# A hybrid decoder layer on eight cores: loading the first weights in parts, and SwiGLU formed in rows before the transposes

## The chip, the cores and the metric

One Trainium2 chip (trn2), eight cores, one program on each. Every core computes 64 of the 512 output rows and shares nothing with the others while it runs, except the memory it reads from. The metric is the time on the device of the slowest core, in microseconds.

## The reference

One decoder layer and a final norm, all in float32, for x of 512 x 1024. The input projection feeds four groups of heads (a mixture of dilated windows, a block-sparse choice, a sliding window with sinks, and attention with a forget gate); their outputs are normed by group and projected back, and a SwiGLU block of inner width 2816 follows.

```python
h = rmsnorm(x, norm1_g[l])
qa, ka, va, qb, kb, vb, qc, kc, vc, qd, kd, vd, fd = jnp.split(h @ w_in[l], offsets, axis=-1)
...  # o_a, o_b, o_c, o_d: attention of the four groups
mix = jnp.concatenate([from_heads(o_a), from_heads(o_b), from_heads(o_c), from_heads(o_d)], axis=-1)
x = x + group_rmsnorm(mix, mix_norm_g[l]) @ w_out[l]
h = rmsnorm(x, norm2_g[l])
x = x + (jax.nn.silu(h @ w_gate[l]) * (h @ w_up[l])) @ w_down[l]
return rmsnorm(x, final_g)
```

## The kernel before

**Pieces and slots.** The host lays all weights out as 100 pieces of mostly 128 x 1024 numbers (512 KB), in the order in which they are used: keys and values of group D, its queries, the other groups, eight output pieces ("out"), 48 gate/up pieces ("gu": six chunks of 512 inner columns, the last of 256, times eight slices of 128 inputs), 22 down pieces. SyncE (SP) issues nearly all loads in that order (`load`, L826). A piece goes into a slot of SBUF; there are 40 slots, of which the first 21 are there from the start and the rest appear as x, the split weights, a bias buffer and the values are done with. SP waits ahead of a load until the slot is free. Within its queue order nothing overtakes.

**Products.** Keys and values are needed for all 512 positions and are computed in three products of rounded halves: ScalarE copies a piece to its high part (`split`, L938; the first two pieces in halves, L943), VectorE subtracts to get the low part (`low_part`, L801; L1075 for the first two), and TensorE forms high x high, low x high and high x low (`first_keys` L1256 to L1259 for the first two key pieces; `thrice` L1231 to L1233 after that). x itself is split the same way, tile by tile (L949, L1080). Everything that concerns only the core's own 64 rows is plain float32 and runs as two products side by side, one for each half of the columns, on the two 64-column halves of the array (`own_rows`, L1238 and L1239).

**Order.** `plan()` writes one list of events, and each engine walks through it and does its own share of every event, in that order. So the order of work on an engine is that of the list, and an engine that waits in one event holds all its later ones.

**The opening.** SP loads the first half of key piece 0, the vectors, x tiles 0 to 3, the other half, x tiles 4 to 7, key piece 1 in halves, then value pieces 2 and 3 (with small tables between). ScalarE's queue loads one row of the mask ("future") and the final gain's row. TensorE runs four products on zeros (`WARM_UP`), spreads the two rows over 128 partitions by products with a row of ones (L1220, L1222), from which VectorE copies the mask (L1066) and the gain (L1084). Then `first_keys` takes all of piece 0 and after it all of piece 1. Two products of the bias table follow (L1345), the first value tile (L1231 and on), the sums of squares of x (L1269), and the other value tiles between the steps of the first norm. SP also stores the bias rows to HBM (L854): it waits for them there, after the loads of pieces 4 to 7.

**The end of attention.** Heads run in eight pairs; scores, exponentials, transposes ("turn"), products with the values, the norm of a group (`norm_mix`), its transposes (`turn_mix`) and the output products (`out`) are interleaved by hand. The two halves of the output (256 columns each) are added to x on VectorE (`keep_y`), transposed (`turn_y`, L1431) for SwiGLU, and put back into PSUM by a product with the identity (`add_y`, L1410), on which the down products accumulate.

**SwiGLU.** For a chunk, partitions 0 to 63 of a bank hold the gate columns and 64 to 127 the up columns. VectorE scales the 512 columns by the norm's root (L1190), TensorE makes four transposes (`turn_gu`, L1456; after the second piece of the next chunk), ScalarE takes silu of the gate halves (L1048), VectorE multiplies (L1196). The last two down pieces are taken by halves of the output, so that ScalarE can square the first half (L1052) beside the products of the second; then come the fold (L1474), mean, root, scaling (L1207, L1058) and stores (L792).

Of the kernel before, what the change touches and what calls it, by code (L numbers as in the profile page):

```python
# [24 lines left out]
P = 128  # L25
CORES = 8
SEQ = 512
# [30 lines left out]
WARM_UP = 4  # L58
# [51 lines left out]


# [39 lines left out]
def plan():  # L151
# [115 lines left out]
    for p, half, tiles in ((0, 0, (0, 1, 2, 3)), (0, 1, (4, 5, 6, 7)), (1, 0, ()), (1, 1, ())):  # L267
        step("split_first", p, half)
# [4 lines left out]
    step("keep_gain")  # L273
# [80 lines left out]
    turn_mix(GROUP_C)  # L354
    scores(GROUP_B)
    for s in AFTER_SCORES:
        free(s, ("scores",))
    exp(6)
# [21 lines left out]
    for half in range(2):  # L380
        for n in (6, 7):
            out(n, half)
        step("keep_y", half)
    step("turn_y", 0)
    step("add_y", 0)

    for c in range(CHUNKS):
        for i, part in enumerate(TURNED_TILES):
# [6 lines left out]
            if (c, i) == (0, 1):  # L395
                step("turn_y", 1)
                step("add_y", 1)
                step("square_y")
            elif (c, i) == (0, 4):
                step("norm_y")  # L400
# [76 lines left out]
def hybrid_layer(nc, x_turned, x_own, weights, vectors, consts, rel_bias, onehot, band_add, future, final_gain, out):  # L477
# [7 lines left out]
    with ExitStack() as ctx:  # L485
# [38 lines left out]
        gain_rows = sb("gain_rows", [P, SEQ])  # L524
# [12 lines left out]
        def flat(t, parts, width):  # L537
# [6 lines left out]
                                                       for i in range(2)]  # L544
# [5 lines left out]
        gain_row, future_row, ones_row = flat(keys, 1, D_MODEL), keys[0:1, 2, :], q_rows[0:1, :]  # L550

        z = keys[:, 1, :]
        x_rows = keys[:, 2, :]
        z_gained = x_rows
        y = keys[:, 3, :]
        bias_flat = flat(bias, P, 6 * SEQ)
# [3 lines left out]
        gu_rows = (flat(q_turned, P, SEQ), rstd_row)  # L560
        x_own_turned = h2
        unread_z = [mix[:, 0:HALF], mix[:, HALF:]]
        silu = probs[:, 1, 0:GU // P * OWN].rearrange("p (b t) -> p b t", t=OWN)
# [12 lines left out]
        first_landed = [[sem(f"first_landed{p}_{half}") for half in range(2)] for p in range(2)]  # L576
# [17 lines left out]
        row_landed = sem("row_landed")  # L594
        rows_spread = sem("rows_spread")
        future_kept = sem("future_kept")
        gain_kept = sem("gain_kept")
# [53 lines left out]
        down_done = sem("down_done")  # L651
        z_squared = sem("z_squared")
# [90 lines left out]
        def gate_bank(c):  # L743

            return ps[:, TURN + c % 2, 0:2 * OWN * (gu_width(c) // P)].rearrange("p (b s t) -> p b s t", s=2, t=OWN)
# [17 lines left out]

        def spread_bank(row):

            return ps[:, TURN + 1 if row == 0 else PROJ_BANKS[2], :]
# [28 lines left out]
        def first_half(half):  # L795
            return slice(half * NK * P // 2, (half + 1) * NK * P // 2)
# [10 lines left out]
        def _(sp):  # L807
# [20 lines left out]
            def load_first(p, half):  # L828
                cols = first_half(half)
                sp.dma_start(raw_piece(p)[:, cols], weights_of(p)[:, cols]).then_inc(first_landed[p][half], 16)  # L830
# [33 lines left out]
        def _(pool):  # L864
# [11 lines left out]
            pool.memset(ones_row, 1.0).then_inc(zeros_ready, 1)  # L876
            pool.memset(zeros, 0.0).then_inc(zeros_ready, 1)
            pool.memset(as_f32(decay[:]), 0.0).then_inc(zeros_ready, 1)
            for e in EVENTS:
                if e[0] == "sum_squares":  # L880
                    pool.wait_ge(x_lo, NK)
                    pool.tensor_tensor(x_own_turned[:], as_f32(h[:, NT - 1, :, 0, OWN:]), as_f32(h[:, NT - 1, :, 1, OWN:]),
                                       ALU.add).then_inc(x_own_kept, 1)
                elif e[0] == "mean_squares":
# [11 lines left out]
                elif e[0] == "mask_bias":  # L896
                    pool.wait_ge(future_kept, 1)
# [30 lines left out]
        def _(act):  # L928
            act.dma_start(future_row, bass.AP(tensor=future.tensor, offset=0, ap=[[SEQ, 1], [1, SEQ]])).then_inc(row_landed, 16)
            act.dma_start(gain_row, bass.AP(tensor=final_gain.tensor, offset=0, ap=[[D_MODEL, 1], [1, D_MODEL]])).then_inc(row_landed, 16)  # L930
            for e in EVENTS:
# [7 lines left out]
                elif e[0] == "split_first":  # L939
                    _, p, half = e  # L940
                    cols = first_half(half)
                    act.wait_ge(first_landed[p][half], 16)
                    act.activation(w_hi[:, p, cols], raw_piece(p)[:, cols], ACT.Copy)\  # L943
                        .then_inc(first_hi[p] if half == 0 else split_hi[p], 1)
# [75 lines left out]
                elif e[0] == "load_x_rows":  # L1020
                    act.wait_ge(scores_ready, 5)
                    for side in range(2):
                        act.dma_start(x_rows[side_rows(side), :], x_own[:, side * SEQ:(side + 1) * SEQ]).then_inc(x_rows_landed, 16)
                elif e[0] == "drain_mix":
# [17 lines left out]
                elif e[0] == "gate":  # L1042
                    c = e[1]
                    act.wait_ge(gu_turned, c + 1)
                    if c >= 1:
                        act.wait_ge(hidden_ready, c)
                    blocks = gu_width(c) // P
# [507 lines left out]
```

## Time and profile before

| | us |
|---|---|
| median of three runs | 216.47 |
| lowest and highest of the three | 195.99, 216.78 |
| the profiled execution's own time | 196.18 |
| its span on the slowest core (core 6) | 194.4 |
| spans of the eight cores | 193.4 to 194.4 |
| TensorE busy / VectorE / ScalarE / GpSimd | 186.5 / 56.0 / 61.2 / 41.3 |
| moved from HBM | 54.42 MB, mean 280 GB/s |

The span runs from the first to the last instruction of one core; the execution's own time is 1.8 us more. PE is TensorE's products, PEld its weight loads, DVE VectorE, ACT ScalarE, POOL GpSimd, SP SyncE; a "q" behind a name is the engine's queue that issues transfers. Busy times of pipelined products overlap, and their ends are modelled; the distance of their starts tells more.

### The profile page before, as it was taken

What the parts mean: (1) busy time and instruction counts of PE and PEld (TensorE: products, weight loads), DVE (VectorE), ACT (ScalarE), POOL (GpSimd) and SP (SyncE); (2) the same over time, 40 slices, a digit from 0 to 9 for tenths busy, and PEclk for the clock granted to TensorE, in tenths of its full rate; (3) what the DMA queues carried; (4) which work ended last, traced back from release to release, by engine and by line L of the source; (5) the groups of instructions that cost most, each with busy time, mean ns of one, the idle gap of its engine ahead of it and who ended that gap; (6) DMA issues with size and microseconds to landing.
All of it is one profiled execution on the core that took longest, in us unless ns stands there. A gap on an engine that the chain in (4) does not pass through costs nothing.

```text
span 194.4 us, 3399 instructions; the slowest of 8 cores (193.4 to 194.4 us)
## 1 busy us (share of the span) xinstructions
PE 186.5 (96%) x1358; PEld 126.5 (65%) x1358; DVE 56.0 (29%) x109; ACT 61.2 (31%) x130; POOL 41.3 (21%) x62
## 2 busy tenths in 40 slices
PE   7998999999999999999999999999999999999990
PEld 3276669989886999788879786533333333666660
DVE  0299340246995300601232411101021020200001
ACT  3486821358224615210256574240000000000011
POOL 3002000999999840100000111001000000000001
PEclk9969999999999999999999999999999999999999
DMA  4999969999999995395999999999999999999702
GB/s 93 288 312 297 328 179 274 303 249 298 316 343 344 346 338 174 111 292 169 269 310 308 294 375 325 312 332 362 328 311 336 336 314 318 343 355 334 228 3 54
DMA packets 17636, 54.42 MB, mean 280 GB/s; under 512 B 2710, under 2 KB 3130, under 8 KB 17620
## 3 DMA queue, kind: packets, MB, share of 16 engines
q1 hardware_dynamic: 16480, 52.96, 85.4%
q0 software_dynamic: 816, 0.84, 1.9%
q10 hardware_dynamic: 324, 0.40, 0.8%
q8 instruction: 11, 0.18, 0.4%
q14 instruction: 5, 0.04, 0.1%
HBM read 53.90 MB, written 0.29 MB: 279 GB/s over the span
## 4 chain that ended last, share of the span: by engine, by line
PE 57%; issue 30%; DMA 4%; SPq 3%; DVE 1%; POOL 1%; ACT 1%; POOLq 0%; ACTq 0%
PE ps L1231 12%; PE ps L1233 11%; PE ps L1232 11%; PE ps L1238 9%; DMA raw<-in_weights 4%; SPq L833 2%; PE ps L1361 2%; PE ps L1389 2%; PE ps L1376 2%; PE ps L1256 1%; PE ps L1257 1%; PE ps L1259 1%; PE ps L1269 1%; DVE w_lo L1075 1%; PE ps L1404 1%
## 5 line engine op out<-in xcount | busy, mean ns | idle before, releaser
L1239 PE MATMUL ps<-raw,h 128*64 128x128 f32 (+2 forms) x120 | 30.6, 400 | 0.0
L1238 PE MATMUL ps<-raw,h 128*64 128x128 f32 (+2 forms) x120 | 30.5, 400 | 0.0
L1231 PE MATMUL ps<-w_hi,h 128*128 128x256 f32 (+1 forms) x96 | 28.2, 294 | 0.0
L1232 PE MATMUL ps<-w_lo,h 128*128 128x256 f32 (+1 forms) x96 | 27.0, 281 | 0.0
L1233 PE MATMUL ps<-w_hi,h 128*128 128x256 f32 (+1 forms) x96 | 27.0, 281 | 0.0
L1238 PEld LDWEIGHTS ps<-raw,h 128*64 128x64 f32 x120 | 14.1, 137 | 12.6 <-issue 11.4
L801 DVE TENSOR_TENSOR w_lo<-raw,w_hi 128x1024 fp32r<-128x1024 f32 (+1 forms) x12 | 16.0, 1347 | 19.7 <-ACT w_hi L938 19.7
L1231 PEld LDWEIGHTS ps<-w_hi,h 128*128 128x128 f32 x96 | 18.1, 189 | 2.4 <-issue 2.2
L1232 PEld LDWEIGHTS ps<-w_lo,h 128*128 128x128 f32 x96 | 18.2, 189 | 0.0
L1233 PEld LDWEIGHTS ps<-w_hi,h 128*128 128x128 f32 x96 | 18.1, 189 | 0.0
L1231 PE MATMUL ps<-h,w_hi 128*128 128x512 f32 (+1 forms) x48 | 17.6, 366 | 0.0
L1233 PE MATMUL ps<-h,w_lo 128*128 128x512 f32 (+1 forms) x48 | 17.2, 357 | 0.0
L1232 PE MATMUL ps<-h,w_hi 128*128 128x512 f32 (+1 forms) x48 | 17.1, 357 | 0.0
L938 ACT ACTIVATE w_hi<-raw 128x1024 fp32r<-128x1024 f32 (+1 forms) x12 | 12.4, 1054 | 11.6 <-PE ps L1233 9.1
L1048 ACT ACTIVATE probs<-ps 128x256 f32<-128x256 f32 (+1 forms) x6 | 2.2, 366 | 41.9 <-PE ps L1456 41.9
L1239 PEld LDWEIGHTS ps<-raw,h 128*64 128x64 f32 x120 | 14.1, 137 | 0.0
L925 POOL TENSOR_TENSOR z_rstd<-z_mean,minus_half 128x1 f32<-128x1 f32 x1 | 0.6, 551 | 57.3 <-DVE z_mean L1205 57.3
L918 POOL TENSOR_TENSOR g_rstd<-g_mean,minus_half 128x1 f32<-128x1 f32 x4 | 2.2, 554 | 47.6 <-DVE g_mean L1161 47.6
L911 POOL COPY bias<-bias 32x480 f32<-32x480 f32 (+1 forms) x12 | 10.5, 876 | 1.5 <-POOL bias L914 0.5
L1231 PEld LDWEIGHTS ps<-h,w_hi 128*128 128x128 f32 x48 | 9.1, 189 | 1.5 <-issue 0.2
L1233 PEld LDWEIGHTS ps<-h,w_lo 128*128 128x128 f32 x48 | 9.1, 189 | 1.4
L968 ACT ACTIVATE vals<-ps,rstd 128x256 f32<-128x256 f32 (+1 forms) x12 | 5.5, 477 | 14.2 <-PE ps L1233 14.2
(178 smaller groups left out, 357.9 us busy)
## 6 DMA issues: line engine op xcount, KB each, us to landing
raw<-in_weights SPq DMA_DIRECT2D x53, 512.0 KB, 16.9
tile_slots<-in_weights SPq DMA_DIRECT2D x16, 512.0 KB, 13.0
split_slots<-in_weights SPq DMA_DIRECT2D x15, 512.0 KB, 13.3
raw<-in_weights SPq DMA_DIRECT2D x11, 256.0 KB, 14.8
raw<-in_x_turned SPq DMA_DIRECT2D x8, 256.0 KB, 6.8
raw<-in_weights SPq DMA_DIRECT2D x2, 520.0 KB, 9.6
bias<-in_weights SPq DMA_DIRECT2D x2, 512.0 KB, 12.8
vals<-in_weights SPq DMA_DIRECT2D x2, 512.0 KB, 15.5
```

What stands on the lines that cost most here:

```text
L801: eng.tensor_tensor(w_lo[:, at % SPLIT, 0:WIDTHS[p]], raw_piece(p), as_f32(w_hi[:, at % SPLIT, 0:WIDTHS[p]]), ALU.subtract).then_inc(split ...
L833: sp.dma_start(x_raw[k], x_turned[k]).then_inc(x_landed[k], 16)
L911: pool.tensor_copy(band[seat + BAND:seat + OWN, 0:w - BAND], band[seat:seat + BAND, BAND:])\
L938: act.activation(w_hi[:, at % SPLIT, 0:WIDTHS[p]], raw_piece(p), ACT.Copy).then_inc(split_hi[at % SPLIT], 1)
L968: v = act.activation(vals[:, full(g) % 2, t, 0:cols], bank_of(what)[:, 0:cols], ACT.Copy, scale=rstd[:, t:t + 1])
L1231: pe.matmul(bank, a[0], b[0], start=first, stop=False)
L1232: pe.matmul(bank, a[0], b[1], start=False, stop=False)
L1233: return pe.matmul(bank, a[1], b[0], start=False, stop=last)
L1238: pe.matmul(bank[side_rows(0), :], rows, low, start=start, stop=stop)
L1239: return pe.matmul(bank[side_rows(1), :], rows, high, start=start, stop=stop)
L1361: mm = pe.matmul(bank[side_rows(seat_of(n, side)), :], q_turned[side_rows(side), n, :], k[side_rows(side), :], start=True, stop=g != GROUP_D)
L1376: mm = pe.transpose(ps[:, TURN + n % 2, ks], probs[:, n % 3, ks], ident)
```

## The change

It has two parts that share the event list.

*The opening.* Pieces 0 and 1 are loaded and split in three parts each (2, 2 and 4 of their 8 slices, `FIRST_PARTS`), interleaved with the x tiles (`FIRST_LOADS`), and `first_keys` takes slice k of both pieces before slice k + 1 of either. The two rows are no longer spread by products: the mask comes by a broadcast load of 256 KB on SP after piece 6, the gain by two broadcast loads of 128 KB on ScalarE's queue after chunk 2 (`load_gain`). The vectors move from SP's queue to ScalarE's. Six warm-up products instead of four. SP no longer waits for the bias rows; GpSimd waits and stores them. The gates' products with the identity become transposes.

*Waits.* `scores(GROUP_B)` comes before `turn_mix(GROUP_C)`; the output halves are dealt differently between `values(6)` and `values(7)`; `turn_y(0)` comes between two output products, and the second `keep_y` after them.

*SwiGLU.* A chunk's bank holds gate and up of the same inner column on one partition (the low half of the inner columns on partitions 0 to 63, the high half on 64 to 127). ScalarE takes silu of the gate columns with the root as its scale, VectorE multiplies by up and the root, and only the product is transposed: two transposes instead of four, then a copy. `add_y` is gone: the down products start their own sum, and VectorE adds y to it at the end, before the squares.

The diff, cut to its core:

```diff
-WARM_UP = 4
+WARM_UP = 6
...
+FIRST_PARTS = ((0, 2), (2, 4), (4, 8))
+FIRST_LOADS = ((0, 0, (0,)), (1, 0, (1,)), (0, 1, ()), (1, 1, (2, 3)), (0, 2, ()), (1, 2, (4, 5, 6, 7)))
...
-    turn_mix(GROUP_C)
     scores(GROUP_B)
     for s in AFTER_SCORES:
         free(s, ("scores",))
+    turn_mix(GROUP_C)
...
     norm_mix(GROUP_A)
+    out(0, 1)
+    values(6)
     out(1, 0)
-    values(6)
-    out(0, 1)
-    out(1, 1)
     values(7)
     for s in AFTER_VALUES:
         free(s, ("values",))
+    out(1, 1)
...
-    for half in range(2):
-        for n in (6, 7):
-            out(n, half)
-        step("keep_y", half)
+    for n in (6, 7):
+        out(n, 0)
+    step("keep_y", 0)
+    out(6, 1)
     step("turn_y", 0)
-    step("add_y", 0)
+    out(7, 1)
+    step("keep_y", 1)
...
+        if c == 2:
+            step("load_gain")
...
-            load_first(0, 0)
-            sp.dma_start(vec[:], vectors).then_inc(vec_landed, 16)
-            for k in range(NK // 2):
-                load_x(k)
-            load_first(0, 1)
-            for k in range(NK // 2, NK):
-                load_x(k)
-            load_first(1, 0)
-            load_first(1, 1)
+            for p, part, tiles in FIRST_LOADS:
+                load_first(p, part)
+                for k in tiles:
+                    load_x(k)
...
-            for p in range(4, 8):
+            for p in range(4, 7):
                 load(p)
-            sp.wait_ge(rows_ready, 2)
-            sp.dma_start(bias_rows.ap(), rows).then_inc(rows_stored, 16)
+            sp.dma_start(valid, bass.AP(tensor=future.tensor, offset=0, ap=[[0, P], [1, SEQ]])).then_inc(future_landed, 16)
+            load(7)
...
+                elif e[0] == "table":
+                    pool.wait_ge(rows_ready, 2)
+                    pool.dma_start(bias_rows.ap(), rows).then_inc(rows_stored, 16)
...
+                elif e[0] == "load_gain":
+                    act.wait_ge(scores_ready, PAIRS)
+                    for side in range(2):
+                        act.dma_start(gain_rows[side_rows(side), :],
+                                      bass.AP(tensor=final_gain.tensor, offset=side * SEQ, ap=[[0, OWN], [1, SEQ]]))\
+                            .then_inc(gain_landed, 16)
...
-            pe.matmul(spread_bank(0), ones_row, future_row, start=True, stop=True).then_inc(rows_spread, 1)
...
-            def first_keys(a):
+            def first_keys():
-                p, bank = PIECE_AT["k", GROUP_D, a], bank_of(("project_k", GROUP_D, a))
-                for k in range(NK):
+                for k, a in ((k, a) for k in range(NK) for a in range(2)):
+                    p, bank = PIECE_AT["k", GROUP_D, a], bank_of(("project_k", GROUP_D, a))
...
-                        mm = pe.matmul(ps[0:HEADS_D, TURN, t * P:(t + 1) * P], vals[:, 0, t, GROUP_COLS:V_COLS], ident,
-                                       start=True, stop=True)
+                        mm = pe.transpose(ps[0:HEADS_D, TURN, t * P:(t + 1) * P], vals[:, 0, t, GROUP_COLS:V_COLS], ident)
...
+                    act.activation(silu[c % 2][:, 0:gu_width(c) // 2], gate_up_rows(c, 0), ACT.Silu, scale=y_rstd[:]).then_inc(silu_ready, 1)
...
+                    dve.scalar_tensor_tensor(gu_rows[c % 2][:, 0:half], gate_up_rows(c, 1), y_rstd[:], silu[c % 2][:, 0:half],
+                                             ALU.mult, ALU.mult).then_inc(gu_rows_ready, 1)
...
+                    dve.tensor_copy(hidden[:, f:f + blocks, :].rearrange("p (s b) t -> p s b t", s=2), gate_bank(c))\
+                        .then_inc(hidden_ready, 1)
...
-                    w = raw_piece(p)
-                    own_rows(bank_of(what)[:, 0:width], h2[:, i, :], w[:, 0:width], w[:, width:], i == 0, i == NK - 1)                        .then_inc(pieces_used, 1)
+                    w = raw_piece(p).rearrange("p (s c) -> p s c", s=2)
+                    own_rows(bank_of(what)[:, 0:width].rearrange("p (s c) -> p s c", s=2), h2[:, i, :], w[:, :, 0:width // 2],
+                             w[:, :, width // 2:], i == 0, i == NK - 1).then_inc(pieces_used, 1)
...
-                    for b in range(gu_width(c) // P):
+                    for b in range(gu_width(c) // 2 // P):
...
-                    pe.matmul(y_bank(half), ident, y[:, half_cols(half)], start=True, stop=False)
...
+                    dve.wait_ge(*z_done(half))
+                    dve.tensor_tensor(z_sum[:, cols], y_bank(half), y[:, cols], ALU.add).then_inc(z_added, 1)
```

## Rows read from the trace of the kernel before

**Rows 1.** Busy time, share of the span and instructions of each engine, core 6

```profile
PE 186.5 (96%) x1358; PEld 126.5 (65%) x1358; DVE 56.0 (29%) x109; ACT 61.2 (31%) x130; POOL 41.3 (21%) x62
```

**Rows 2.** Chain of work that ended last: start, length, what

```profile
132.61 57.28 issue
```

**Rows 3.** Timeline of SP: the last weight load on core 6, then core 3

```profile
166.91 1.44 SPq L826 DMA_DIRECT2D split_slots<-in_weights  x1
...
167.22 1.48 SPq L826 DMA_DIRECT2D split_slots<-in_weights  x1
```

**Rows 4.** Tile view of that load: issue to landing, core 6, core 3

```profile
DMA to landing us min/median/max: 18.6/18.6/18.6
...
DMA to landing us min/median/max: 18.0/18.0/18.0
```

**Rows 5.** Timeline of core 6 at the end

```profile
187.23 0.38 PE L1238 MATMUL ps<-split_slots,bias 128*64 128x256 f32 x1
...
188.39 0.42 DVE L1201 TENSOR_TENSOR keys<-ps,gain_rows 128x256 f32<-128x256 f32 x1 [15.61 <-ACT mix L1052]
```

**Rows 6.** Timeline of TensorE on core 3: first product on the last piece

```profile
186.34 0.38 PE L1238 MATMUL ps<-split_slots,bias 128*64 128x256 f32 x1
```

**Rows 7.** Waits of SP: total, times, longest

```profile
SPq L826 <- DVE w_lo L801: 22.2, 4, 15.7
...
SPq L854 <- DVE probs_turned L1133: 11.3, 1, 11.3
```

**Rows 8.** Stretches: length, busy times (instructions), PEclk, DMA share, GB/s

```profile
75.00:82.00 7.00, 7.00 (x38) 5.77 (x36) 2.72 (x4) 2.37 (x3) 0.56 (x1) 1.00 0.30 93
...
120.00:140.00 20.00, 19.70 (x118) 8.46 (x116) 2.90 (x7) 3.91 (x12) 1.00 (x2) 1.00 1.00 334
```

**Rows 9.** Timeline of the opening, core 6

```profile
1.31 6.02 PE L1217 MATMUL ps<-q_turned 128*128 128x512 f32 x8 [1.31 <-POOL minus_half L875]
...
15.14 0.63 ACT L943 ACTIVATE w_hi<-raw 128x512 fp32r<-128x512 f32 x1 [0.83 <-DMA raw<-in_weights]
...
16.00 0.64 ACT L943 ACTIVATE w_hi<-raw 128x512 fp32r<-128x512 f32 x1 [0.23 <-DMA raw<-in_weights]
...
17.59 0.50 PE L1256 MATMUL ps<-h,w_hi 128*128 128x512 f32 x1 [0.66 <-DVE w_lo L1075]
...
21.74 1.24 DVE L801 TENSOR_TENSOR w_lo<-raw,w_hi 128x1040 fp32r<-128x1040 f32 x1 [1.80 <-ACT w_hi L938]
...
23.06 0.39 PE L1259 MATMUL ps<-h,w_hi 128*128 128x512 f32 x1
...
24.45 0.39 PE L1231 MATMUL ps<-w_hi,h 128*128 128x260 f32 x1
```

**Rows 10.** Timeline after the opening: core 6 (first row), core 3

```profile
27.52 1.48 PE L1269 MATMUL ps<-bias,const 128*32 128x512 f32 x10
...
21.84 1.24 DVE L801 TENSOR_TENSOR w_lo<-raw,w_hi 128x1040 fp32r<-128x1040 f32 x1 [1.79 <-ACT w_hi L938]
...
26.84 1.48 PE L1269 MATMUL ps<-bias,const 128*32 128x512 f32 x10
```

**Rows 11.** Stretch 10 to 15 us, columns as above: core 6, then core 3

```profile
10.00:15.00 5.00, 5.00 (x17) 3.94 (x18) 5.00 (x9) 3.71 (x6) 0.00 (x0) 0.72 1.02 306
...
10.00:15.00 5.00, 5.00 (x21) 3.21 (x19) 4.95 (x8) 3.92 (x7) 0.00 (x0) 1.00 0.97 283
```

**Rows 12.** Chain of work in the middle, start, length

```profile
42.03 0.96 PE ps L1338 x8
...
125.33 0.43 PE ps L1410 x2
```

**Rows 13.** Timeline of TensorE within SwiGLU, core 6

```profile
135.20 0.59 PE L1238 MATMUL ps<-split_slots,h 128*64 128x512 f32 x1
...
135.63 0.59 PE L1238 MATMUL ps<-split_slots,h 128*64 128x512 f32 x1
...
136.16 0.66 PE L1456 MATMUL ps<-const,q_turned 128*128 128x128 f32 x4
```

More of the change, by code:

```diff
@@ L264, in out @@
                 use("out", n, 0)
-    for p, half, tiles in ((0, 0, (0, 1, 2, 3)), (0, 1, (4, 5, 6, 7)), (1, 0, ()), (1, 1, ())):
-        step("split_first", p, half)
+    for p, part, tiles in FIRST_LOADS:
+        step("split_first", p, part)
         for k in tiles:
@@ L549, in hybrid_layer @@
         zeros = mix[0:HEADS_D, 0:SEQ]
[L550 removed]
+        gain_rows = keys[:, 0, :]
         z = keys[:, 1, :]
@@ L560, in hybrid_layer @@
         gu_rows = (flat(q_turned, P, SEQ), rstd_row)
+        silu = [probs[:, i, 0:GU // 2] for i in range(2)]
         x_own_turned = h2
         unread_z = [mix[:, 0:HALF], mix[:, HALF:]]
-        silu = probs[:, 1, 0:GU // P * OWN].rearrange("p (b t) -> p b t", t=OWN)
         with ExitStack() as first:
@@ L575, in hybrid_layer @@
         slot_landed = [sem(f"slot_landed{i}") for i in range(SLOTS)]
-        first_landed = [[sem(f"first_landed{p}_{half}") for half in range(2)] for p in range(2)]
+        first_landed = [[sem(f"first_landed{p}_{part}") for part in range(len(FIRST_PARTS))] for p in range(2)]
         first_hi = [sem(f"first_hi{p}") for p in range(2)]
@@ L743, in gate_bank, with gate_up_rows @@
         def gate_bank(c):
-            return ps[:, TURN + c % 2, 0:2 * OWN * (gu_width(c) // P)].rearrange("p (b s t) -> p b s t", s=2, t=OWN)
+            return ps[:, TURN + c % 2, 0:OWN * (gu_width(c) // P)].rearrange("p (b s t) -> p s b t", s=2, t=OWN)
+        def gate_up_rows(c, part):
+            half = gu_width(c) // 2
+            return bank_of(("gate_up", c, 0))[:, part * half:(part + 1) * half]
         def table_bank(part):
@@ L793, in store, with first_cols @@
                     .then_inc(out_stored, 16)
-        def first_half(half):
-            return slice(half * NK * P // 2, (half + 1) * NK * P // 2)
+        def first_cols(part):
+            return slice(FIRST_PARTS[part][0] * P, FIRST_PARTS[part][1] * P)
         def low_part(eng, p):
@@ L1235, in own_rows @@
             def own_rows(bank, rows, low, high, start, stop):
-                pe.matmul(bank[side_rows(0), :], rows, low, start=start, stop=stop)
-                return pe.matmul(bank[side_rows(1), :], rows, high, start=start, stop=stop)
+                pe.matmul(bank[side_rows(0)], rows, low, start=start, stop=stop)
+                return pe.matmul(bank[side_rows(1)], rows, high, start=start, stop=stop)
             def rows_of(k, t, end=None):
@@ L1244, in rows_of @@
                 return h[:, tiles, k, 0, :], h[:, tiles, k, 1, :]
-            def first_keys(a):
-                p, bank = PIECE_AT["k", GROUP_D, a], bank_of(("project_k", GROUP_D, a))
-                for k in range(NK):
+            def first_keys():
+                for k, a in ((k, a) for k in range(NK) for a in range(2)):
+                    p, bank = PIECE_AT["k", GROUP_D, a], bank_of(("project_k", GROUP_D, a))
                     (hi, lo), (x_high, x_low) = weight(p, k * P, P), rows_of(k, 0, NT)
-                    if k == 0:
-                        pe.wait_ge(first_lo[p], 1)
-                    elif k == NK // 2:
-                        wait_split(pe, p)
+                    for part, (first, _) in enumerate(FIRST_PARTS):
+                        if k == first and part < LAST_PART:
+                            pe.wait_ge(first_lo[p], part + 1)
+                        elif k == first:
+                            wait_split(pe, p)
                     pe.wait_ge(x_hi, k + 1)
@@ L1406, in _ @@
                     mm.then_inc(turns_done, 1)
-                elif e[0] == "add_y":
-                    half = e[1]
-                    pe.wait_ge(y_kept, half + 1)
-                    pe.matmul(y_bank(half), ident, y[:, half_cols(half)], start=True, stop=False)
                 elif e[0] == "out":
@@ L1460, in _ @@
                     p, cols = PIECE_AT["down", f, 0], half_cols(half)
+                    if f == 0:
+                        pe.wait_ge(y_kept, half + 1)
                     wait_landed(pe, p)
@@ L1463, in _ @@
                     w = raw_piece(p)
-                    mm = own_rows(y_bank(half), hidden[:, f, :], w[:, cols], w[:, SEQ + cols.start:SEQ + cols.stop], False,
+                    mm = own_rows(y_bank(half), hidden[:, f, :], w[:, cols], w[:, SEQ + cols.start:SEQ + cols.stop], f == 0,
                                   f == FC - 1)
```

104 lines of the change are left out of this document (42 added, 62 removed).

## The prediction

> **What bounds the kernel now.** The page comes first: TensorE is busy 186.5 us of the span of 194.4, and no other engine passes 31% [rows 1]. The chain of waits says the same of the end: its last 57 us before the final norm are "issue", time in which nothing visible was waited for [rows 2]. So TensorE's own list of products sets the pace. But the busy share hides how close a second bound is. The queue's timeline and the landing view of the last weight piece show it: on core 6 it is issued at 166.91 and lands 18.6 us later, at 185.5 [rows 3, 4], and TensorE first touches it at 187.23 [rows 5]: 1.7 us of reserve. On core 3 it lands at 167.22 + 18.0 = 185.2 and is wanted at 186.34 [rows 3, 4, 6]: 1.1 us. A saving on TensorE larger than that is worth nothing at the end unless the weight stream moves too.
>
> What moves the stream? Between 75 and 82 us it runs at 93 GB/s, between 120 and 140 at 334 with the DMA engines' share at 1.00 [rows 8]. The dip is SP's wait of up to 15.7 us on the low-part subtractions [rows 7]: all slots are full, and TensorE's progress frees them. From there the stream runs to the end with issues far ahead of landings. So its end moves with what TensorE has saved by about 80 us, and with nothing saved later.
>
> **The change part by part.** The sum is made on the profiled execution, 196.18 us, which is its span plus 1.8. Of the three unprofiled runs one took 195.99; the other two, and so the median of 216.47, are 20 us longer with no row here that says why. I forecast an execution of the profiled kind.
>
> *Opening.* The parts of 128 KB, the k-interleaved keys and the dropped row products let TensorE work while x lands. Warm-ups: four products end at 1.31 + 6.02 = 7.3 [rows 9]; two more are four records of 512 float32 columns, which at the high clock follow each other by 0.43 [rows 13], so they end near 9.0; no key product could have started much sooner. The 48 key products at 0.238 (24 of them start from 17.59 to 23.06 [rows 9]) end at 20.4, the two table products add 1.1, and the value projection starts near 21.5 instead of 24.45 [rows 9]. What is late next is that projection's second half: it needs piece 3, which VectorE, after a wait on ScalarE's copy, has subtracted at 21.74 + 1.24 = 22.98 [rows 9]. Neither its load nor the four squares ahead of the copy change. The first half needs 1.5 us (half of 24.45 to 27.52 [rows 9, 10]), so TensorE is there at 23.0, with no cover left, and ends the tile at 22.98 + 1.5 = 24.5 against 27.52: **3.0 us gained** on core 6. On core 3 the subtraction ends at 21.84 + 1.24 = 23.08, the tile at 24.6 against 26.84: **2.2 us**. Removing the two row copies from VectorE and the vector load from SP is inside this; the limit is the subtraction either way. Low bound: the small parts slow the loads, priced below; high bound 3.0.
>
> *Moved bias-row store.* SP no longer stands 11.3 us at L854 [rows 7] ahead of pieces 8 and on; POOL stands there instead, with its x_own sum and norm root behind it. The rows are ready about 24, after piece 3's subtraction; the root is asked for two value tiles (3.1 us each [rows 9, 10]) after the squares' sum begins, and that is the cover. The earlier loads fill slots that then sit full until 79 us, so I give this nothing. The 256 KB mask broadcast falls in the same time and costs nothing.
>
> *Gate transposes.* Eight records take 0.96 us [rows 12]; as transposes four should do (a transpose shows one record each [rows 13]): 0 to 0.5 us, I take 0.5. It comes before 80 us, so it moves the stream.
>
> *Later TensorE work.* The two add_y products go, 0.43 each [rows 12]: 0.9. Transposes of gate/up fall from 22 to 11; four take 0.66 us with their drain, and by columns (512 in 0.43) one is 0.11 [rows 13]: 1.2, at most 1.8. Scores before turn_mix(C), and out before values and turn_y, cover waits of tenths; 0 to 0.6, I take 0.3. Halves of two strips as moving operand: the key products already read x in four strips of 128 and keep 0.238 [rows 9], so nothing. Together **2.4 us**, all after 80 us. The silu on ScalarE and the product on VectorE, each on 256 columns, are covered by the next chunk's first two pieces (1.7 us); behind ScalarE's wait there stands only the next silu and, once, the gain load.
>
> *Stream.* The gain rows, 256 KB on ScalarE's queue during chunk 2, share the engines: 0.262 MB at 334 GB/s [rows 8], **0.8 us later**.
>
> *Tail.* The add on VectorE now stands between the last product and the square: a like one took 0.42 [rows 5], with the handover **0.55 us lost**. Nothing covers it.
>
> Sum, core 3: last landing 185.2 - 2.2 - 0.5 + 0.8 = 183.3; TensorE would be ready at 186.34 - 2.2 - 0.5 - 2.4 = 181.2, so it waits 2.1 us. From first use to the end took 193.5 - 186.34 = 7.16; the end is 183.3 + 7.16 + 0.55 + 0.1 = 191.1. Core 6 the same way: 185.5 - 3.0 - 0.5 + 0.8 = 182.8, end 190.6. The slowest core sets it: 191.1 + 1.8 = **192.9 us**, 1.7% less than 196.18. Of about 6 us saved, half is given back to the stream and the tail.
>
> **A rule against the parts.** Two halves of 256 KB reach ScalarE at 15.14 and 16.00, 0.86 us apart [rows 9]. The Trainium skill, "DMA: Bandwidth & Descriptors", section Bandwidth, says to batch transfers to a mebibyte because small ones cost a larger share of overhead. No row here shows a 128 KB weight load; by its sense the parts lose, by the row a load of half the size takes half the time.
>
> **Rivals.** *TensorE stays the bound* because the stream can go faster than it had to. Then all savings count: core 3 186.34 - 5.1 + 7.16 + 0.55 = 189.0, core 6 the same, 190.8 us. For it: the stream was never waited for, so its top speed is unproven. Against: issues run 18 us ahead of landings, at 334 GB/s. The Trainium skill, same page, section Specifications, puts a core's share of HBM at about 358 GB/s; if the last 85 us ran at that they would shrink by 5.7 us (an estimate from the page) and this rival would hold.
>
> *The small parts are slow*: if each 128 KB part takes the 0.86 us of a 256 KB one, four parts make piece 3 land 1.7 us later, the gain of core 3 falls to 0.5, and the time is 194.6.
>
> *The change does not move the stream*: it is limited by bytes from 40 us on and the dip at 75 to 82 only shortens. Last landing 185.5 + 0.8, end 194.0, time 195.8. The dip of 93 GB/s speaks against it.
>
> *Slower: the key products at the low clock.* On core 6 the granted clock fell to 0.72 over 10 to 15 us, on core 3, at the same work, it stayed 1.00 [rows 11]: at the lower of its two levels, 1.2 GHz, a product takes twice its 0.238. Nothing covers it, since TensorE reaches piece 3's subtraction just in time. All 48 at the low level: 48 x 0.19 = 9.1 us, 202 us; it decides (200.1) from about 38 products on. The Trainium skill, "TensorE: Matmul & The Clock Gate", Part 1, says sustained work releases the low clock; by that rule unbroken warm-ups keep 2.4 GHz, and this rival falls. Core 3 fits, core 6 shows the fall after one-row products that the change removes.
>
> **How the numbers follow.** Forecast 0.53 (its own range 191.5 to 194.3: opening 2.2 to 3.0, transposes 0 to 0.5, landings that differ by a microsecond between cores); TensorE bound 0.20 at 190.8; small parts 0.13 at 194.6; stream unmoved 0.09 at 195.8; low clock 0.05 at 202. About 2% is what a measurement of this kernel can tell from no change, 192.3 and 200.1 here. Faster: the TensorE rival and the lower third of the forecast, 0.38. Slower: the low clock, 0.05. Same: the rest, 0.57. The range takes in the TensorE rival's edge and the parts' case and leaves out the low clock and the top of the unmoved stream: 190.3 to 195.6.
>
> **What would show it.** The squares' sum (L1269 before) starts near 24.5 on all cores, with piece 3's subtraction ending just before its tile's second half: opening right. The last piece lands at 183 and TensorE's first product on it follows within 0.2 us: the stream is the bound. If instead that product comes a microsecond or more after the landing, the TensorE rival holds. The end lies 7.7 us behind that product. Key products spaced 0.43 would show the low clock. The prediction is wrong if the stream's rate after 85 us leaves 334 by more than 2%.

## The result and the profile after

| | before | after |
|---|---|---|
| time, median of 7 runs each (us) | 196.18 | 194.25 |
| ratio to before, 95% interval | | 0.9915 (0.990 to 0.993) |
| profiled execution, own time | 196.18 | 195.05 |
| spans of the eight cores | 193.4 to 194.4 | 189.5 to 193.3 |

In these runs the change is faster by 0.85%, inside two per cent. It was forecast at 192.9 and took 194.25. When it was run again the ratio was 0.9982 (0.994 to 1.0024), which can't be told from no change (e5 below). Some executions are longer, of the kernel before by some 20 us (the 216.47 ahead of the prediction is one), of the change one at 198.22; no comparison below counts such an execution, of any kernel.

The spans of all cores after, in the profiled execution, from the view of the cores:

```profile
core 0: 189.5 us, clock 0.992
core 1: 193.3 us, clock 0.990
core 2: 192.0 us, clock 0.990
core 3: 190.6 us, clock 0.998
core 4: 190.7 us, clock 0.996
core 5: 192.8 us, clock 0.990
core 6: 191.8 us, clock 0.991
core 7: 190.6 us, clock 0.996
```

This is the main reading. In the profiled executions the mean span fell by 2.4 us, from 193.8 to 191.4, but the slowest core alone sets the time, and it gained 1.1. Taken in twos (0 and 1, 2 and 3, and so on) the means are 191.4, 191.3, 191.8 and 191.2: the pairs agree within 0.6 us, and the difference lies inside them.

The page of core 1, the slowest: busy times, and the end of the chain of waits.

```profile
PE 183.6 (95%) x1337; PEld 123.1 (64%) x1337; DVE 53.5 (28%) x111; ACT 62.1 (32%) x132; POOL 41.7 (22%) x62
```

```profile
129.85 58.94 issue
```

TensorE is 2.9 us less busy here than on core 6 in [rows 1], and the chain still ends in "issue" as in [rows 2]. As before the prediction, neither shows the bound. These do: the tile view of the last weight loads on core 1 (their issues, the last at 167.5), the landing of the last two of them, and the timeline at the end.

```profile
L834 SPq DMA_DIRECT2D split_slots<-in_weights x4: 1050/1354/1746, 163.2 to 167.5; - x4
```

```profile
DMA to landing us min/median/max: 18.1/18.3/18.6
```

```profile
185.58 0.43 PE L1238 MATMUL ps<-split_slots,bias 128*64 128x256 f32 x1 [0.62 <-DMA split_slots<-in_weights]
...
186.74 0.42 ACT L1062 ACTIVATE mix<-keys 128x256 f32<-128x256 f32 x1 [20.76 <-DVE keys L1205]
186.74 0.42 DVE L1209 TENSOR_TENSOR keys<-keys 128x256 f32<-128x256 f32 x1
...
187.14 0.42 DVE L1205 TENSOR_TENSOR keys<-ps,keys 128x256 f32<-128x256 f32 x1
...
187.60 0.42 ACT L1062 ACTIVATE mix<-keys 128x256 f32<-128x256 f32 x1 [0.35 <-DVE keys L1205]
```

The last piece lands at 185.54, and TensorE's first product on it follows 0.04 us later, after a wait for that load. [Rows 5, 6] showed no such wait. Seven cores stand like this, core 0 follows after 0.26. From there to the end it takes 7.63 to 7.71 us (7.13 to 7.20 before): the add of y at L1205 now stands ahead of the square.

The opening, core 0 and then core 1: ScalarE's first copy of weights, VectorE's subtraction of piece 3, the second half of the first value tile, the sum of squares.

```profile
4.00 0.42 ACT L947 ACTIVATE w_hi<-raw 128x256 fp32r<-128x256 f32 x1 [1.54 <-DMA raw<-in_weights]
...
21.72 1.24 DVE L809 TENSOR_TENSOR w_lo<-raw,w_hi 128x1040 fp32r<-128x1040 f32 x1 [1.80 <-ACT w_hi L942]
...
23.02 0.39 PE L1231 MATMUL ps<-w_hi,h 128*128 128x260 f32 x1 [0.28 <-DVE w_lo L809]
...
24.66 1.48 PE L1271 MATMUL ps<-bias,const 128*32 128x512 f32 x10
...
6.24 0.42 ACT L947 ACTIVATE w_hi<-raw 128x256 fp32r<-128x256 f32 x1 [3.78 <-DMA raw<-in_weights]
...
19.15 1.07 ACT L942 ACTIVATE w_hi<-raw 128x1040 fp32r<-128x1040 f32 x1 [1.52 <-DMA raw<-in_weights]
...
23.29 1.24 DVE L809 TENSOR_TENSOR w_lo<-raw,w_hi 128x1040 fp32r<-128x1040 f32 x1 [1.79 <-ACT w_hi L942]
...
24.59 0.39 PE L1231 MATMUL ps<-w_hi,h 128*128 128x260 f32 x1 [0.64 <-DVE w_lo L809]
...
26.23 1.06 PE L1271 MATMUL ps<-bias,const 128*32 128x512 f32 x8
```

On both cores the value tile's second half waits for the subtraction, as forecast. On core 1 everything is 1.6 us later: its first 128 KB is copied at 6.24, piece 2 at 19.15. Before, the first copy came at 3.5 to 4.5 on all eight; now the pairs have 4.00 and 6.24, 5.91 and 4.01, 3.73 and 6.28, 5.13 and 6.70, an early and a late core in each.

Stretches of core 1, columns as in [rows 8]:

```profile
10.00:15.00 5.00, 4.77 (x19) 3.31 (x19) 3.88 (x7) 4.12 (x7) 0.00 (x0) 1.00 1.03 352
75.00:82.00 7.00, 7.00 (x37) 5.42 (x36) 3.40 (x5) 2.20 (x4) 0.56 (x1) 1.00 0.56 157
...
120.00:140.00 20.00, 19.83 (x108) 7.51 (x104) 2.65 (x7) 4.07 (x11) 0.55 (x1) 1.00 1.00 334
140.00:160.00 20.00, 20.00 (x94) 6.54 (x92) 2.41 (x6) 0.95 (x2) 0.00 (x0) 1.00 0.99 307
```

The dip of 93 GB/s on core 6 [rows 8] (118 on core 1 before) is filled to 157: the stream starts earlier. SyncE's first load after its pause shows by how much, on core 1 before and after:

```profile
78.21 0.33 SPq L826 DMA_DIRECT2D raw<-in_weights  x1
```

```profile
77.01 0.33 SPq L834 DMA_DIRECT2D raw<-in_weights  x1
```

Over the eight cores this moment went from 78.2 to 79.1 before to 75.4 to 77.0 after, 2.1 us earlier on the mean. From it to the landing of the last piece it takes 106.2 us on the mean before and 107.2 after. From 90 to 180 us the cores move 323 to 326 GB/s before and 322 to 326 after: the rate did not change. The granted clock is full (1.00) from 10 to 15 us on all cores; before, it was 0.66 to 0.72 on five of the eight, core 6 among them [rows 11].

### The profile page after: what moved, and what is told of

It is laid out like the page before. It is cut to its first block, busy times and chain, and to the rows that moved or that the text cites. A ratio compares the mean times of both kernels' runs of the same rounds, so it can differ in the third digit from the quotient of the medians.

```text
span 193.3 us, 3362 instructions; the slowest of 8 cores (189.5 to 193.3 us)
## 1 busy us (share of the span) xinstructions
PE 183.6 (95%) x1337; PEld 123.1 (64%) x1337; DVE 53.5 (28%) x111; ACT 62.1 (32%) x132; POOL 41.7 (22%) x62
## 4 chain that ended last, share of the span: by engine, by line
PE 53%; issue 31%; DMA 5%; SPq 4%; ACT 2%; DVE 1%; POOL 1%; POOLq 0%; DVEq 0%; ACTq 0%
PE ps L1231 12%; PE ps L1233 10%; PE ps L1232 10%; PE ps L1238 9%; DMA raw<-in_weights 5%; SPq L841 2%; PE ps L1388 2%; PE ps L1360 2%; PE ps L1375 2%; SPq L838 2%; ACT w_hi L942 1%; ACT bias L956 1%; PE ps L1271 1%; PE ps L1403 1%; DVE w_lo L809 1%
## 5 line engine op out<-in xcount | busy, mean ns | idle before, releaser
L1058 ACT ACTIVATE probs<-ps,y_rstd 128x256 f32<-128x256 f32 (+1 forms) x6 | 2.7, 457 | 32.0 <-PE ps L1239 32.0
## 6 DMA issues: line engine op xcount, KB each, us to landing
raw<-in_weights SPq DMA_DIRECT2D x53, 512.0 KB, 18.4
```

## The experiments

Each kernel is timed against the kernel before on its own chip. The kernel before takes 196.7 to 197.2 there, not 196.2, so ratios stand beside times; expectations in microseconds were made on the first chip's numbers. e5 to e8 ran on chip 6, the others on chip 7; for the two runs above the record names no chip, and they are called the first chip's here. "e1" is experiment 1, and so on. The spans of every execution are known; means over the executions of each kernel:

| kernel | mean of the cores (us) | difference within a pair | slowest core |
|---|---|---|---|
| change, first chip | 191.2 | 1.7 | 192.6 |
| before (beside e5) | 194.3 | 0.75 | 195.3 |
| e5 the change again | 193.3 | 2.1 | 195.1 |
| e6 2 us early | 195.0 | 2.5 | 196.8 |
| e7 late | 195.5 | 0.9 | 196.8 |
| e8 gain early | 192.1 | 1.7 | 193.8 |
| e1 opening alone | 193.1 | 1.4 | 194.4 |
| e2 SwiGLU alone | 193.8 | 1.1 | 195.0 |
| e3 vectors on SyncE | 193.8 | 2.2 | 195.5 |
| e4 halves | 193.0 | 2.9 | 195.4 |
| e9 halves and vectors | 193.4 | 1.3 | 194.8 |
| e10 sum, gain, squares | 191.6 | 1.2 | 192.7 |
| e11 the same with e9 | 191.7 | 1.2 | 193.1 |
| e12 before, vectors on ScalarE | 194.3 | 1.6 | 196.1 |

A pair is cores 0 and 1, 2 and 3, and so on. Within an execution the spans of a pair's cores lean against each other. Over six executions of the change on its first chip, the deviations from the mean of the eight correlate with -0.81 inside the pairs and with -0.15 to 0.27 in other ways of pairing the eight. Inside the pairs the other kernels with the changed opening have -0.37 to -0.77, the kernel before -0.21 to -0.34.

**Each part alone.** e1 restores the old SwiGLU, `add_y` and order of the waits in the changed kernel; e2 puts the new ones into the old.

```diff
-    step("turn_y", 0)
-    out(7, 1)
-    step("keep_y", 1)
+    step("add_y", 0)
...
-                    for b in range(gu_width(c) // 2 // P):
+                    for b in range(gu_width(c) // P):
```

> The changed opening (parts, interleaved keys, broadcast loads, gate transposes) with the old SwiGLU, add_y on TensorE and the old order of the three waits. Stream theory (the last weight piece's landing sets the end; only what TensorE saves before about 80 us moves it): the 2.4 us of late TensorE work come back without effect and the tail loses its 0.55 us add, so 194.25 - 0.55 = 193.7 us, a little faster than the full change; TensorE touches the last piece within about 0.2 us of its landing on the slow cores. Rival, TensorE is the bound: 194.25 + 2.4 - 0.55 = 196.1 us.

> The changed SwiGLU, the add at the end and the three waits on the old opening. Stream theory: the stream ends where it did (core 6: 185.5), TensorE would be ready for its last piece at 187.23 - 2.4 = 184.8 and now waits for it; the gain is the old reserve of 1.1 to 1.7 us less the tail's 0.55, so 195.0 to 195.6 us. Rival, TensorE is the bound: 196.18 - 2.4 + 0.55 = 194.3 us.

e1: 196.17 us, ratio 0.9955 (0.9923 to 0.9987). e2: 196.60 us, 0.9966 (0.9931 to 1.0001). By the times e2 fits the stream theory (0.994 to 0.997 of 196.18) and not its rival (0.990), and e1 fits neither of its two forecasts (0.987 and 1.000): it lies between. The traces decide. e1, core 2, its slowest; then e2, core 4, its slowest:

```profile
187.09 0.43 PE L1235 MATMUL ps<-split_slots,bias 128*64 128x256 f32 x1 [0.61 <-DMA split_slots<-in_weights]
```

```profile
187.98 0.43 PE L1248 MATMUL ps<-split_slots,bias 128*64 128x256 f32 x1 [0.61 <-DMA split_slots<-in_weights]
```

Even with the late products back, TensorE waits for the last piece (on six cores of e1 and all eight of e2 its first product follows the landing by 0.04 us): the stream is the bound under either part alone. What e1's stream would have been with the new SwiGLU on that chip was not measured, so its time settles nothing by itself.

**Two delays.** The change again, as baseline; then the same with extra products, at 28 us (e6, L1310) and in the third SwiGLU chunk (e7, L1445).

```diff
+                        if (g, t, k) == (GROUP_D, 1, 0):
+                            for _ in range(16):
+                                pe.matmul(bank_of(e)[:, 0:cols], tile[0], w[0], start=True, stop=True)
...
+                    if (c, i) == (2, 0):
+                        for _ in range(5):
+                            own_rows(bank_of(what)[:, 0:width].rearrange("p (s c) -> p s c", s=2), h2[:, i, :], w[:, :, 0:width // 2],
+                                     w[:, :, width // 2:], True, True)
```

> The changed kernel as it is, as the baseline of the three that follow on the same chip. Both theories: 0.985 to 0.993 of the kernel before; every core's first product on the last piece within 0.3 us of its landing, the landings spread over some 4 us between cores.

> The changed kernel with 16 extra products (about 2 us by the value tile's spacing: 24 products in 3.07 us) ahead of the second value tile of group D, near 28 us; they write a bank that the tile then starts anew. Theory A, the stream's last uninterrupted run begins when TensorE frees slots near 77 us and then takes a fixed time: the slots come free 2 us later, the last landing too, and the time rises by about 2 us over the changed kernel. Theory B, the stream is fixed by its bytes from the start and the pause near 77 us only takes up slack: the time rises by under 0.5 us.

> The changed kernel with 5 extra pairs of products (about 2.1 us by the 0.43 us between two gate/up pieces) ahead of the third SwiGLU chunk, near 140 us. Theory A and theory B alike, the stream's end sets the time: the wait for the last piece takes up the delay and the time changes by under 0.5 us. Rival, TensorE is the bound: the time rises by 2.1 us.

e5: 196.70 us, 0.9982 (0.994 to 1.0024). e6: 198.65, 1.009 (1.005 to 1.013). e7: 198.48, 1.0064 (1.0027 to 1.0101).

e5 misses its 0.985 to 0.993. Its trace shows the same bound (all eight cores start on the last piece 0.04 us after its landing) and a slower stream: from 90 to 180 us the cores move 314 to 320 GB/s, against 322 to 326 of the same kernel on the first chip, and the mean core ends 2.1 us later (193.3 for 191.2). The kernel before, which TensorE bounds, is on the mean only 0.5 us longer there (194.3 for 193.8 in the first chip's profile). So what the change wins depends on how fast the stream runs where it is measured; that rests on one trace of the change from each of the two.

The dose of e6, TensorE on core 1:

```profile
28.77 2.20 PE L1310 MATMUL ps<-w_hi,h 128*128 128x260 f32 x16
30.82 0.28 PE L1231 MATMUL ps<-w_hi,h 128*128 128x260 f32 x1
```

2.05 us put in early cost 1.9 on the slowest core and 1.6 on the mean of the cores: theory A. SyncE's first load after the pause comes 1.5 us later on the mean of the cores, and from there to the last landing it takes 108.6 us, as in e5 (108.4). The dose of e7 is double what was written: 0.43 us is the distance of two records of one line, and a pair of these products shows two records of each line. ScalarE's silu of the second and third chunk, core 1:

```profile
138.78 0.47 ACT L1058 ACTIVATE probs<-ps,y_rstd 128x256 f32<-128x256 f32 x1 [6.91 <-PE ps L1239]
150.46 0.47 ACT L1058 ACTIVATE probs<-ps,y_rstd 128x256 f32<-128x256 f32 x1 [11.20 <-PE ps L1239]
```

The wait there is 11.20 against 6.91 in other chunks: 4.29 us put in late. They cost 1.7, so 2.6 were free. What was waited for on TensorE of core 1 after 85 us (total, times, longest) was in e5

```profile
PE ps L1238 <- DMA split_slots<-in_weights: 1.5, 2, 0.9
```

and in e7 the same view has no wait for weights. The delay used up the slack and made TensorE the bound on all eight cores (its first product on the last piece comes 0.3 to 3.5 us after the landing), and the spans drew together (195.0 to 196.9; within a pair 0.9 us instead of 2.1). Early time counts about one for one; late time counts beyond some 2.6 us. If TensorE had been the bound already, the 4.29 us would have cost 4.29.

**The gain rows.** They get a buffer of their own and are loaded by SyncE behind piece 34, ahead of the wait at 61 to 77 us.

```diff
             for p in range(11, len(PIECES)):
                 load(p)
+                if p == 34:
+                    for side in range(2):
+                        sp.dma_start(gain_rows[side_rows(side), :],
+                                     bass.AP(tensor=final_gain.tensor, offset=side * SEQ, ap=[[0, OWN], [1, SEQ]]))\
+                            .then_inc(gain_landed, 16)
```

> The changed kernel with the gain rows in a buffer of their own, loaded by SyncE behind piece 34, while the stream stands for full slots; the 256 KB no longer share the engines with the weights after 85 us. If the stream's end sets the time at 334 GB/s: 0.8 us less than the changed kernel. If the load hides anyway: no change within 0.3 us.

e8: 195.31 us, 0.9921 (0.987 to 0.9972), on the mean of the executions 1.3 less than e5 on the same chip (the mean of the cores 1.25 less). The load, core 4:

```profile
61.46 1.34 SPq L862 DMA_DIRECT2D gain_rows<-in_final_gain  x2
77.17 1.47 SPq L832 DMA_DIRECT2D raw<-in_weights  x2
```

Here the pause ends no later (75.7 to 78.4, against 75.6 to 79.7), and from there to the last landing it takes 106.9 us on the mean of the cores, against 108.4 in e5. So placed where the stream stands, the load costs nothing that shows. During chunk 2 it cost 1.3 to 1.5 us, more than the 0.8 of its bytes at 334 GB/s (the 0.8 lies at the edge of what the scatter of the times allows, and outside that of the means of the cores).

**The late first loads.** Four kernels: the vectors back on SyncE's queue (e3), halves of 256 KB instead of parts (e4), both (e9), and the kernel before with the vectors on ScalarE's queue as its one edit (e12). The first hunk is e4's, the second e3's, e9 has both; the last is e12's.

```diff
-FIRST_PARTS = ((0, 2), (2, 4), (4, 8))
+FIRST_PARTS = ((0, 4), (4, 8))
...
-            act.dma_start(vec[:], vectors).then_inc(vec_landed, 16)
+                if (p, part) == (0, 0):
+                    sp.dma_start(vec[:], vectors).then_inc(vec_landed, 16)
...
-            sp.dma_start(vec[:], vectors).then_inc(vec_landed, 16)
+            act.dma_start(vec[:], vectors).then_inc(vec_landed, 16)
```

> The full change with the vector load back on SyncE's queue, behind the first part of key piece 0. Theory A, the vector load on ScalarE's queue is what makes the first 128 KB part land late on half of the cores (ScalarE's first copy starts at 6.24 us on core 1 of the changed kernel and at 4.00 on core 0): all cores then start near 4 us, the opening of the slow cores gains 1.2 to 1.5 us, and the time falls to about 193.0. Theory B, the small parts themselves or the chip's shared memory at the start cause it: half of the cores still start 2 us late, time 194.0 to 194.6.

> The full change with key pieces 0 and 1 loaded in two halves of 256 KB instead of three parts of 128, 128 and 256 KB, still interleaved with x. If the small parts are what delays the opening on half of the cores, piece 3 lands there about 1.2 to 1.7 us earlier and the time is near 193.0. If they are not, the keys begin later by about one part and the second half of the first value tile still waits for the subtraction of piece 3 where it did: 194.2 to 194.6.

> The full change with both edits at once: halves of 256 KB instead of three parts, and the vector load back on SyncE's queue. It is the fourth cell of the square whose others are the change itself, the vectors alone and the halves alone. If the vector load and the small parts each hold the first loads back, pieces 2 and 3 land where the old opening has them (about 17.8 and 19.8 us) on all cores, and the time falls to 0.983 to 0.988 of the kernel before. If the interleaved order of the loads is the cause, they still land near 19 and 21 and the time stays at 0.99 to 1.00.

> The kernel before with one edit: the vector load on ScalarE's queue, ahead of its two row loads. If the vector load on a second queue delays the first weights, ScalarE's first copy starts at 6 us or later on some cores (3.5 to 4.5 us on all eight before); the time rises by at most 0.5 us, since four squares and VectorE's subtraction follow. If not: first copies at 3.5 to 4.5, the same time.

e3: 197.37 us, 0.9998 (0.9969 to 1.0026). e4: 197.31, 1.0002 (0.9976 to 1.0027). e9: 196.56, 0.9983 (0.9951 to 1.0016). e12: 197.72, 1.0047 (1.0011 to 1.0083). ScalarE's first copy in e12, core 2 and core 3:

```profile
4.29 0.63 ACT L943 ACTIVATE w_hi<-raw 128x512 fp32r<-128x512 f32 x1 [0.99 <-DMA raw<-in_weights]
...
7.20 0.63 ACT L943 ACTIVATE w_hi<-raw 128x512 fp32r<-128x512 f32 x1 [3.84 <-DMA raw<-in_weights]
```

One edit turns 3.5 to 4.5 us on all cores into an early and a late core in each pair (5.42 and 7.33, 4.29 and 7.20, 6.53 and 3.71, 5.27 and 8.14) and makes the old kernel slower by 0.5%, 0.9 us where at most 0.5 was expected. The move of the vector load is the cause of the late first landing: every kernel here that has it on ScalarE's queue shows late cores, and none that has it on SyncE's shows a first copy after 5.6 us. Whether it is the second queue that counts, or that x's first tile then follows the first weights 0.45 us sooner on SyncE's, no run separates. But taking it back wins no time that shows. e3 and e4 lie above both of their expected ranges, which were made from the first chip's 194.25. In e3 the first copies are at 3.1 to 4.2 us on seven cores (5.53 on core 3), yet piece 2 is copied at 18.4 to 20.1. In e9 the first copies are at 3.6 to 4.8 everywhere, and piece 2 is still late, core 7:

```profile
4.33 0.63 ACT L948 ACTIVATE w_hi<-raw 128x512 fp32r<-128x512 f32 x1 [2.30 <-DMA raw<-in_weights]
...
19.54 1.07 ACT L943 ACTIVATE w_hi<-raw 128x1040 fp32r<-128x1040 f32 x1 [2.40 <-DMA raw<-in_weights]
```

In the kernel before that copy started at 17.66 on this core, and with the old opening on e9's chip, in e2, at 17.93. From 6 to 12 us the cores move 320 GB/s on the mean before and 324 in e2, 266 in the change and 274 in e9. The changed order of the loads is what e9 still has of the edits to SyncE's queue up to piece 3, so it is the suspect; the old order alone in the changed kernel was not tried, and why the order should matter stays open. The change was not run beside these on their chip; elsewhere it gave 0.9915 and 0.9982. The rule against the parts that the prediction weighed finds no support: with the vectors on SyncE parts give 0.9998 and halves 0.9983, within the intervals.

**Candidates.** e10 joins e8, `add_y` back on TensorE (no add in the tail), and the split of piece 3 behind two squares instead of four; e11 adds the edits of e9.

```diff
-    for half in range(2):
+    for half, tiles in ((0, (0, 1)), (1, range(2, NK))):
         split(2 + half)
...
+    step("add_y", 0)
```

> A candidate: the change with the gain loaded while the stream stands (as in the run before), the sum with y put back on TensorE ahead of the stream's end (add_y, two products of 0.43 us) so that the tail loses its 0.5 us, and the split of piece 3 behind two squares of x instead of four. Stream theory: last product to end back at 7.15 to 7.2 us from 7.7, slots free about 0.5 us earlier, so 1.0 us less than the 0.992 of the run with the gain alone: 0.985 to 0.989 of the kernel before. TensorE-bound rival: add_y costs 0.9 and nothing is won: 0.992 to 0.995.

> The candidate of the run before with halves and with the vectors on SyncE's queue. If both hold the first loads back: 0.5 to 1 us better than that candidate, 0.980 to 0.985 of the kernel before. If the interleaved order is the cause: equal to it within 0.3%.

e10: 194.49 us, 0.9876 (0.984 to 0.9911). e11: 194.82, 0.9897 (0.9863 to 0.9932), equal to it within the intervals. e10 has the lowest ratio of the study; its interval overlaps that of the change on the first chip (0.990 to 0.993), and the change itself did not run on e10's chip. At its end on core 3, the slowest, the square reads the sum directly:

```profile
185.46 0.43 PE L1233 MATMUL ps<-split_slots,bias 128*64 128x256 f32 x1 [0.47 <-DMA split_slots<-in_weights]
...
186.15 0.38 ACT L1061 ACTIVATE mix<-ps 128x256 f32<-128x256 f32 x1 [18.86 <-PE ps L1234]
```

From the first product on the last piece to the end it takes 7.11 to 7.20 us instead of 7.63 to 7.71: 0.5 regained. On this core and on core 6 the two products of `add_y` lie in TensorE's slack, and the first product on the last piece still follows its landing by 0.04 us. On cores 0, 4, 5 and 7 it comes 0.9 to 1.8 us after the landing: there TensorE is the bound again, and the slack is used up. The moved split ends the subtraction earlier where piece 3 lands early (22.34 on core 0), but the sum then waits for the last squares; the first issue after the pause comes at 75.6 to 77.5, as in e8 (75.7 to 78.4), so the 0.5 us expected of it did not come.

## Why the prediction was right, and what it mis-sized

*The bound moves from TensorE to the weight stream*: right. The first product on the last piece follows its landing by 0.04 us on seven cores, and e7 has 2.6 us of slack where 2.1 was forecast for core 3. The rival "TensorE stays the bound" falls with these landings and with e7. The last sign of being wrong, a rate that leaves 334 GB/s by more than 2%, was met (322 to 326 from 90 to 180 us), but it was badly chosen: 334 is one stretch of 20 us, and the kernel before moves 323 to 326 from 90 to 180 us itself.

*Only what TensorE saves by 80 us moves the stream*: right, e6 against e7. So "the change does not move the stream" falls too.

*On the two cores that were worked out* the ends come out 0.5 us early and 1.2 late: core 3 was to land at 183.3 and end at 191.1, and did at 182.84 and 190.6; core 6 at 182.8 and 190.6, and did at 184.04 and 191.8. On core 3 that is partly luck. Its first load after the pause came 2.3 us earlier (78.24 to 75.92) and not the 2.7 of opening and transposes, but the stretch from there to the landing did not grow by the 0.8 of the gain rows (106.99 to 106.92). On core 6 the two were 2.6 instead of 3.5, and 1.2 instead of 0.8.

*Opening, 2.2 to 3.0 us, "neither its load nor the four squares ahead of the copy change"*: this step failed on the cores that set the time. The limit was named rightly, VectorE's subtraction of piece 3. But its load did change, by its neighbours: the moved vector load makes the first weights land late on some cores (e12), and the new order of the loads is a suspect that no run tested alone. The sum of squares starts at 24.66 to 25.44 on cores 0, 3, 4, 6 and 7, and at 26.10 to 26.23 on 1, 2 and 5, where the gain is 0.6 to 0.8 (core 1: 26.80 to 26.23). Core 3 gained 1.7 and core 6 2.5. The prediction counted the vector load's move inside the gain; by e12 it is a loss. The rival of slow parts had the size of the slow cores, 0.5, and the wrong cause: with the 128 KB parts gone (e4, e9) piece 2 is as late, up to 19.6.

*The slowest core.* The forecast took core 3 for the slowest and allowed a microsecond between landings; they lie 3.9 us apart (181.66 to 185.54). By the forecast's terms core 1 would have landed at 185.08 - 2.2 - 0.5 + 0.8 = 183.2. It landed 2.3 later: 1.5 because its first load after the pause came 1.2 earlier (78.21 to 77.01) and not 2.7, 0.85 because the stretch from there to the landing grew by 1.65 (106.87 to 108.52) and not by 0.8. The mean of the cores moved by 2.4 where the sums of cores 3 and 6 say 2.4 and 3.8. What the forecast of the slowest core missed was the spread: 191.1, its time for core 3, is near the mean of the cores (191.4, profiled), and the slowest ended at 193.3.

*Gain rows, 0.8*: mis-sized, 1.3 to 1.5 by e8; on the first chip the stretch after the pause grew by 1.0, mean of the cores. *Tail, 0.55*: right, 0.5. *Low clock*: it did not come. Its price was also summed too low: products that take twice 0.238 lose 0.238 each, 11.4 us for 48 and not 9.1. *Moved store of the bias rows and mask load*, nothing: no run took these apart. *Transposes*: the gates' take four records, 0.60 us for 0.96 [rows 12], so 0.36 of the 0.5; SwiGLU's two take 0.44 against 0.66 for four [rows 13], late time that e7 shows to be worth nothing. Timeline of TensorE, core 1:

```profile
40.67 0.60 PE L1339 MATMUL ps<-const,vals 128*4 128x128 f32 x4
...
133.39 0.44 PE L1452 MATMUL ps<-const,q_turned 128*128 128x128 f32 x2
```

## What to carry to other kernels

When a change shortens the engine that all cores are bound by equally, the next bound may be one that they share unequally, and then the time is the slowest core's: forecast the spread, not only the mean. Before trimming work, ask whether it lies ahead of the last moment at which it can move the transfers; here 2 us at 28 us are worth 1.9, and the first 2.6 us at 140 nothing. Once transfers set the end, a load of 256 KB belongs where the stream stands, and work moved off the engine with slack onto the tail should go back, until that slack is used up. And what such a change wins need not come again where the stream is slower: here 0.9915 once and 0.9982 once.

## What the runs showed of the hardware that was not expected

Cores 0 and 1, 2 and 3, 4 and 5, 6 and 7 behave as if each pair shared what the weights come through. While TensorE is the bound the two of a pair end 0.75 to 0.9 us apart (before, e7); bound by the stream 1.1 to 2.9, one early and one late around a mean that in the first profile differs by 0.6 between pairs. Part of this is the opening: in e12, where TensorE is the bound on seven cores, they are 1.6 apart after an uneven start. The Trainium skill, "DMA: Bandwidth & Descriptors", section Bandwidth, says that two cores of one HBM domain that stream at once get about half of it each. That the two share fits the spans. The shares differ by little: from 90 to 180 us the changed kernel's cores move 322 to 326 GB/s, two of a pair within 2 of each other. But one per cent of the last 107 us is 1.1 us, as much as the slowest core gained in the profiled executions, and which of the two is late changes from execution to execution. No run here shows what it is that they share.

A 13.5 KB load that moves from SyncE's queue, behind the first weights, to ScalarE's, where it is issued at 0.75 us beside them, makes those land 2 to 4 us later on one core of each pair (e12; first copies at 6.5 to 8.1 instead of 3.5 to 4.5 us). Why it picks one of the two was not found.
